# A new order of the input units in a two-layer GLA, convolution, attention and expert step

## The diff under test

The units come in the order latent, A, B, Q, K, CQ, V, G. TensorE puts the gate logits between the two halves of A, the running sums behind B, and the rotation and the norms of the latents at and inside V. ScalarE's and VectorE's lists are reordered with them: the exponentials of the decays now stand ahead of the copy of Q and the rounding of CQ, the copy of CQ behind both exponentials of the decayed keys. Tap 0 is taken while the projection runs, taps 1 to 3 after the latents' norms, and the later groups of taps have new bounds. Two buffers (`acc` and `sg`) change places in memory, and the load of the second expert waits for `gla_ready` in place of `conv_mixed`.

```diff
-WIN = [[(W_CKV, 160), (W_GF, 32)], [(W_Q, 256)], [(W_K, 256)], [(W_CQ, 256)],
-       [(W_A, 256)], [(W_B, 256)], [(W_V, 256)], [(W_G, 256)]]
-U_CKV, U_Q, U_K, U_CQ, U_A, U_B, U_V, U_G = range(8)
+WIN = [[(W_CKV, 160), (W_GF, 32)], [(W_A, 256)], [(W_B, 256)], [(W_Q, 256)],
+       [(W_K, 256)], [(W_CQ, 256)], [(W_V, 256)], [(W_G, 256)]]
+U_CKV, U_A, U_B, U_Q, U_K, U_CQ, U_V, U_G = range(8)
...
                 sp.wait_ge(*cvar_psum.at(l, 1))
-                sp.wait_ge(*conv_mixed.at(l, 2))
+                sp.wait_ge(*gla_ready.at(l, 1))
                 expert(1)
...
# ScalarE
                 input_hi(U_V)
                 for d in range(2):
                     act.wait_ge(*dk_ready.at(l, d + 1))
                     act.activation(kdec[:, d], kdec[:, d], ACT.Exp).then_inc(dke_ready.sem, 1)
-                act.wait_ge(*unit_done.at(l, win_at(U_B) + 1))
-                act.activation(th[:, :, :].rearrange("p m t -> p (m t)"), B[4][:, :], ACT.Tanh, scale=0.5).then_inc(th_ready.sem, 1)
+                act.wait_ge(*unit_done.at(l, win_at(U_CQ) + 1))
+                act.activation(raw_c[:, 1:3, :].rearrange("p m t -> p (m t)"), B[5][:, :], ACT.Copy).then_inc(copied.sem, 1)
                 input_hi(U_G)
+                act.wait_ge(*copied.at(l, COPIED_CQ))
+                act.activation(sq_c[:, :, :], raw_c[:, :, :], ACT.Square).then_inc(csq_ready.sem, 1)
...
# TensorE
-                input_unit(U_Q, B[6])
-
+                pe.wait_ge(*winlo_ready.at(l, U_A))
+                input_products(B[3][:, 0:T], U_A, 0)
...
-                input_unit(U_K, B[7])
-                input_unit(U_CQ, B[5])
+                input_products(B[3][:, T:2 * T], U_A, 1).then_inc(unit_done.sem, 1)
+                input_unit(U_B, B[4])
...
-                input_unit(U_A, B[3])
+                input_unit(U_Q, B[6])
+                input_unit(U_K, B[7])
+                input_unit(U_CQ, B[5])
...
# VectorE
                 decayed_keys(0)
+                dve.wait_ge(*glu_ready.at(l, 1))
+                taps(0, 1)
                 input_lo(U_G)
+                decayed_keys(1)
...
-                taps(0, 3)
+                taps(4, 6)
                 masked(0)
-                taps(3, 12)
+                taps(6, 13)
...
-                taps(12, 16)
+                taps(13, 16)
...
-                taps(16, 21)
+                taps(16, 23)
...
-                taps(21, 28)
+                taps(23, 30)
...
-                taps(28, CONV_K)
+                taps(30, CONV_K)
```

More of the change, by code:

```diff
@@ L297, in build @@
             kp = ms("kp", [P, HEADS_M * KEYS])
-            acc = ms("acc", [P, 2, NS, N])
+            sg = ms("sg", [P, PAIRS, T])
             raw_c = ms("raw_c", [P, 3, T])
@@ L308, in build @@
             vS = ms("vS", [P, NS, 256])
-            sg = ms("sg", [P, PAIRS, T])
             la = ms("la", [P, NS, 512])
@@ L315, in build @@
             kdec = ms("kdec", [P, 2, NS * PAIRS, NB, N])
+            acc = ms("acc", [P, 2, NS, N])
         Ks = kp[0:QK, :].rearrange("p (h n) -> p h n", n=KEYS)
@@ L646, in _ @@
                 pool.wait_ge(*kde_ready.at(l, 1))
+                pool.wait_ge(*copied.at(l, COPIED_K))
                 pool.tensor_tensor(kd[:, :, :, :], kd[:, :, :, :],
@@ L755, in _ @@
                 first_norm(l)
-                input_hi(U_K)
+                input_hi(U_B)
                 def modulation(g, bank):
@@ L767, in _ @@
                 act.activation(gfb[0:2 * RANK, :], B[1][QK:P, T:2 * T], ACT.Copy).then_inc(copied.sem, 1)
[L768 to L771, removed]
                 act.wait_ge(*u_ready.at(l, 1))
@@ L775, in _ @@
                 act.activation(u1[:, :, :], u1[:, :, :], ACT.Ln, bias=1.0).then_inc(sp_ready.sem, 1)
[L776 to L782, removed]
+                input_hi(U_Q)
+                act.wait_ge(*unit_done.at(l, win_at(U_B) + 1))
+                act.activation(th[:, :, :].rearrange("p m t -> p (m t)"), B[4][:, :], ACT.Tanh, scale=0.5).then_inc(th_ready.sem, 1)
                 for d in range(2):
@@ L786, in _ @@
                     act.activation(bS[:, d, :, :].rearrange("p c t -> p (c t)"), B[2 * d][:, :], ACT.Copy).then_inc(b_copied.sem, 1)
[L787 to L792, removed]
+                input_hi(U_K)
                 act.wait_ge(*b_copied.at(l, 2))
@@ L800, in _ @@
                 ins.then_inc(kde_ready.sem, 1)
+                act.wait_ge(*unit_done.at(l, win_at(U_Q) + 1))
+                act.activation(qT[:, :, :, :].rearrange("p s r t -> p r s t"),
+                               B[6][:, :].rearrange("p (r s t) -> p r s t", r=2, s=2), ACT.Copy, scale=DK ** -0.5).then_inc(copied.sem, 1)
+                input_hi(U_CQ)
+                act.wait_ge(*par_landed.at(l, 0))
+                act.activation(ckvn[:, N:2 * N], cckv, ACT.Copy).then_inc(ctxT_copied.sem, 1)
+                act.activation(kr[NOPE:QK, N:2 * N], ckr[NOPE:QK, :], ACT.Copy).then_inc(ctxT_copied.sem, 1)
                 act.wait_ge(*dq_ready.at(l, 1))
                 act.activation(qd[:, :, :, :], qd[:, :, :, :], ACT.Exp).then_inc(dqe_ready.sem, 1)
+                act.wait_ge(*unit_done.at(l, win_at(U_K) + 1))
+                act.activation(kT[:, :, :, :].rearrange("p s r t -> p r s t"),
+                               B[7][:, :].rearrange("p (r s t) -> p r s t", r=2, s=2), ACT.Copy).then_inc(copied.sem, 1)
                 input_hi(U_V)
@@ L1069, in _ @@
                 pe.matmul(B[5][NOPE:QK, 2 * N:3 * N], rot, kr[NOPE:QK, 2 * N:3 * N], start=True, stop=True).then_inc(rot_psum.sem, 1)
[L1071 to L1077, removed]
                 pe.wait_ge(*winlo_ready.at(l, U_V))
@@ L1082, in _ @@
                     ins = input_products(B[0][:, s * T:s * T + T], U_V, None, s)
+                    if s == 0:
+                        pe.wait_ge(*csq_ready.at(l, 1))
+                        pe.wait_ge(*copied.at(l, COPIED_CKV))
+                        pe.matmul(B[1][:, 0:T], ones, sq_c[:, 0, :], start=True, stop=True)
+                        for m in range(2):
+                            ins = pe.matmul(B[1][:, T:2 * T], ones, sq_c[:, 1 + m, :], start=(m == 0), stop=(m == 1))
+                        ins.then_inc(cms_psum.sem, 1)
                 ins.then_inc(unit_done.sem, 1)
@@ L1563, in _ @@
                 first_norm(l)
-                input_lo(U_K)
+                input_lo(U_B)
                 def modulation(g, bank):
@@ L1586, in _ @@
                 ins.then_inc(u_ready.sem, 1)
-                input_lo(U_CQ)
                 dve.wait_ge(*sp_ready.at(l, 1))
                 dve.tensor_tensor(la[:, :, :], la[:, :, :], u1[:, :, :], ALU.subtract).then_inc(la_ready.sem, 1)
-                input_lo(U_A)
-                input_lo(U_B)
+                input_lo(U_Q)
+                dve.wait_ge(*unit_done.at(l, win_at(U_A) + 1))
+                dve.wait_ge(*th_ready.at(l, 1))
+                dve.scalar_tensor_tensor(zp[:, 0, :, PAD:PAD + N], th[:, 0, :].rearrange("p (s t) -> p s t", s=2), 1.0,
+                                         B[3][:, 0:T].rearrange("p (s t) -> p s t", s=2), ALU.add, ALU.mult)
+                dve.scalar_tensor_tensor(zp[:, 1, :, PAD:PAD + N], th[:, 1, :].rearrange("p (s t) -> p s t", s=2), 1.0,
+                                         B[3][:, T:2 * T].rearrange("p (s t) -> p s t", s=2), ALU.add, ALU.mult).then_inc(glu_ready.sem, 1)
                 dve.wait_ge(*b_copied.at(l, 2))
@@ L1603, in _ @@
                 dve.tensor_scalar(qd[:, :, :, :], qd[:, :, :, :], CLAMP, None, ALU.min).then_inc(dq_ready.sem, 1)
[L1604 to L1654, removed]
@@ L1666, in taps, with key_decays @@
                         link(ins)
+                def key_decays(d):
+                    ref = BLK // 2 - 1 + d
+                    cum = bS[:, d].rearrange("p c (i t) -> p c i t", t=BLK)
+                    link(dve.tensor_tensor(kdec[:, d], cum[:, :, :, ref:ref + 1].broadcast_to([P, C, NB, N]),
+                                           bS[:, d].unsqueeze(2).broadcast_to([P, C, NB, N]), ALU.subtract))
+                    dve.tensor_scalar(kdec[:, d], kdec[:, d], CLAMP, None, ALU.min).then_inc(dk_ready.sem, 1)
@@ new lines, in _, with decayed_keys @@
+                kflat = kT[:, :, :, :].rearrange("p s r t -> p (s r) t")
+                def decayed_keys(d):
+                    dve.wait_ge(*dke_ready.at(l, d + 1))
+                    dve.tensor_tensor(kdec[:, d], kdec[:, d], kflat.unsqueeze(2).broadcast_to([P, C, NB, N]), ALU.mult).then_inc(kt_ready.sem, 1)
+                input_lo(U_K)
+                key_decays(0)
+                input_lo(U_CQ)
+                key_decays(1)
+                input_lo(U_V)
+                dve.wait_ge(*copied.at(l, COPIED_Q))
@@ new lines, in _ @@
+                dve.wait_ge(*qxe_ready.at(l, 1))
+                dve.tensor_tensor(qx[:, :, :, :], qx[:, :, :, :], qT[:, 1:2, :, :].broadcast_to([P, 2, PAIRS, N]), ALU.mult).then_inc(qx_ready.sem, 1)
+                dve.wait_ge(*dqe_ready.at(l, 1))
```

(26 more changed lines are left out.)

## The program it belongs to

```
m = silu(cond) @ ada_w + ada_b            # six modulation vectors per layer
h = rms_norm(x) * (1 + sc1) + sh1
q, k, v, g, gf, gb, u_conv, cq, ckv, krope = h @ w_in, split     # 1984 columns
# GLA: per-channel decay log_sigmoid(gate), both directions
o_gla  = rms_norm(scan_fwd(q, k, v) + scan_bwd(q, k, v)) * silu(g)
# convolution: a * sigmoid(b), 31 taps per channel, layer norm, silu
o_conv = silu(layer_norm(conv31(a * sigmoid(b)) + conv_b))
# latent attention
o_mla  = softmax(scale * q_up(rms_norm(cq)) @ k_up(rms_norm(ckv))) @ v_up(rms_norm(ckv))
x = x + g1 * (concat(o_gla, o_conv, o_mla) @ w_out)
x = x + g2 * experts(modulate(x))         # 32 experts, top 2
```

## Baseline

| what | before |
|---|---|
| median of the runs | 915.58 us |
| the profiled execution, its own time | 916.67 us |
| its span | 914.9 us |
| TensorE busy | 833.9 us (91%) |
| VectorE busy | 416.7 us (46%) |
| ScalarE busy | 327.9 us (36%) |
| the chain that ended last | PE 77%, DMA 11%, DVE 7%, ACT 3% |
| TensorE waiting for `Qs` of VectorE (L973) | 6.1 us in 2 waits |
| TensorE waiting for expert weights (L1349) | 7.9 us and 6.2 us |

### One profiled run, no edit

How to read it: one execution, slowest core, us unless ns; L and a number is a source line. 1 busy time by engine, 2 the same in 40 slices (tenths; PEclk the granted TensorE clock), 3 DMA queues, 4 the chain that set the end, 5 groups by cost and what they waited for, 6 DMA issues and landing times.

```text
span 914.9 us, 20453 instructions
## 1 busy us (share of the span) xinstructions
PE 833.9 (91%) x8812; PEld 570.8 (62%) x8812; DVE 416.7 (46%) x889; ACT 327.9 (36%) x722; POOL 137.9 (15%) x140
## 2 busy tenths in 40 slices
PE   4799999997959999999979998998699999999996
PEld 2299656865626666655555985677556666666554
DVE  1349988255303322323264797952543232323225
ACT  2457217142313233322245842442333223323222
POOL 0000100000302231324200002000012222222320
PEclk9799989999979999999998998999799999999998
DMA  9963945949999999999953477364489999999971
GB/s 375 419 223 139 381 184 219 381 171 389 424 417 415 414 412 413 416 412 412 388 225 138 138 276 272 145 271 162 174 347 385 395 416 410 415 416 410 399 278 47
DMA packets 66857, 291.00 MB, mean 318 GB/s; under 512 B 22084, under 2 KB 22564, under 8 KB 40656
## 3 DMA queue, kind: packets, MB, share of 16 engines
q1 hardware_dynamic: 47216, 279.28, 75.7%
q0 software_dynamic: 17728, 9.84, 3.6%
q10 hardware_dynamic: 1824, 0.58, 0.3%
HBM read 376.22 MB, written 1.47 MB: 413 GB/s over the span
## 4 chain that ended last, share of the span: by engine, by line
PE 77%; DMA 11%; DVE 7%; ACT 3%; SPq 1%; issue 1%; ACTq 0%; DVEq 0%
PE bank L1349 16%; PE bank L1021 9%; PE bank L1380 8%; PE bank L1392 7%; PE bank L1258 6%; DMA ring<-in_moe_w 5%; PE bank L1319 5%; PE bank L1360 5%; PE bank L973 4%; DMA later<-in_moe_w 3%; DMA ada<-in_ada 3%; PE bank L1139 2%; PE bank L1041 1%; PE bank L1422 1%; PE bank L1042 1%; PE bank L1162 1%
## 5 line engine op out<-in xcount | busy, mean ns | idle before, releaser
L1891 DVE TENSOR_TENSOR hid<-bank,act 128x64 f32<-128x64 f32 x94 | 21.1, 225 | 253.1 <-ACT act L931 253.1
L923 ACT ACTIVATE part<-bank 128x256 f32<-128x256 f32 x94 | 36.1, 384 | 186.5 <-PE bank L1349 186.3
L1392 PE MATMUL bank<-sT,hT 128*128 128x256 f32 (+1 forms) x384 | 101.8, 392 | 0.0
L1349 PE MATMUL bank<-later,hg 128*32 128x256 f32 x1536 | 94.5, 387 | 7.7 <-DMA later<-in_moe_w 6.2
L1349 PE MATMUL bank<-ring,hg 128*32 128x256 f32 x1472 | 90.3, 386 | 11.0 <-DMA ring<-in_moe_w 7.9
L1883 DVE COPY hT<-bank 32x256 f32<-32x256 f32 x188 | 78.0, 415 | 5.8 <-PE bank L1380 2.5
L1349 PEld LDWEIGHTS bank<-later,hg 128*32 128x32 f32 x1536 | 45.8, 111 | 44.2 <-issue 11.2
L1349 PEld LDWEIGHTS bank<-ring,hg 128*32 128x32 f32 x1472 | 44.3, 111 | 46.5 <-issue 12.2
L916 ACT ACTIVATE hT<-bank 32x256 f32<-32x256 f32 x188 | 70.9, 377 | 6.6 <-PE bank L1380 3.1
L1360 PEld LDWEIGHTS bank<-cst,part 128*128 128x128 f32 x376 | 49.3, 191 | 38.3 <-ACT part L923 25.9
L668 POOL DMA_INDIRECT ring<-in_moe_w,row_up x28 | 28.3, 1010 | 294.4 <-DVE row_down L1828 224.2
(11 more groups left out here) (310 smaller groups left out, 1420.9 us busy)
## 6 DMA issues: line engine op xcount, KB each, us to landing
later<-in_moe_w SPq DMA_DIRECT2D x96, 1024.0 KB, 11.3
ring<-in_moe_w SPq DMA_DIRECT2D x96, 1024.0 KB, 11.4
ring<-in_ada SPq DMA_DIRECT2D x40, 1024.0 KB, 7.8
ring<-in_win SPq DMA_DIRECT2D x14, 1024.0 KB, 9.1
ada<-in_ada SPq DMA_DIRECT2D x8, 1024.0 KB, 15.2
ring<-in_wout SPq DMA_DIRECT2D x8, 1024.0 KB, 7.1
ops<-in_ops POOLq DMA_DIRECT2D x2, 1616.5 KB, 14.0
ring<-in_win_ckv SPq DMA_DIRECT2D x2, 768.0 KB, 8.6
```

The costliest lines, as they stand in the source:

```text
L923: act.activation(part[:, par, :], B[4][:, 0:256], ACT.Copy).then_inc(part_ready.sem, 1)
L1349: ins = pe.matmul(B[4][CAP * c:CAP * c + CAP, 0:256], hg[:, buf, k + c % 2, c0:c0 + CAP], w[c // 2][:, (k + c % 2) * 256:(k + c % 2) * 256 ...
L1392: ins = pe.matmul(B[r][:, j * T:j * T + T], yS[rows, q % 2, (2 * r + j) * P:(2 * r + j + 1) * P], sT[rows, q % 2, :], start=(q == 0 and j ...
```

## A guess before measuring

The prediction took TensorE to bound the projection, its units already gapless, so the new order could not shorten it. Two layers times 1.6 us of added delays gave 3.2 us: 918.8 us, 80% range 915.3 to 921.8.

## Measured

The kernel now needs 0.59% more time.

The changed kernel takes 921.57 us (median of 13 runs, 918.58 to 924.71) where the kernel before takes 915.84 us in the same sessions. The ratio is 1.0059, 95% interval 1.0042 to 1.0076: slower by about 5.4 us.

The account below looks back on a forecast made before the run.

Parts of the forecast that it names:

- late softmax: Mixing part: seven taps instead of five before the row maxima start exponentials 1.8 us later; about 1.0 us per layer reaches the path.
- late copy: Projection, ahead of V: the copy of CQ, behind both exponentials of the decayed keys, delays the rotation; 0.6 us per layer.
- early taps and the earlier load don't shorten the path: Convolution and second expert's load: the convolution's end isn't seen releasing TensorE, and the queue's next fetch waits for the output projection.
- the convolution's end would be ready at the same time: Convolution: taps saved at the end leave it ready at the same time as before, because its other work starts later.
- The stated way to the other side: Mixing part's end waits more for convolution or second expert: 1.8 us per layer back, about 912 us; faster by over 0.3%: 0.13.

## Afterwards

### Why the prediction was right in its direction and short in its size

The forecast was 918.8 us, slower; the kernel took 921.57, inside the stated range of 915.3 to 921.8, near its upper end. The sum was two layers times a late softmax of 1.0 us and a late copy of 0.6 us. The softmax cost more, a part that the granted clock takes was left out, and the late copy can't be seen in the time; so it is partly luck that the errors left the time inside the range.

**The main cause, as foreseen: seven taps instead of five ahead of the row maxima.** In the changed kernel with only the last taps' bounds put back, the time is 916.3 us, 0.9991 of before (0.9978 to 1.0004), against 921.57 us, 1.0059 of before, with the change as it is. In the kernel before with only these bounds moved to those of the change, it is 919.38 us, 1.0040 of before (1.0027 to 1.0053). So this part alone is enough for a loss, and without it there is none. VectorE stays as busy as it was (416.7 us before, 416.3 after); the two taps were only brought from a place where TensorE didn't wait for them to one where the softmax did.

**The mis-sized term: about 1.0 us per layer from the late softmax.** It measured 1.45 and 1.89 us in the two layers. Both are the growth of the stretch from the third modulation product's end to the output projection, 36.20 and 36.21 us before, 37.65 and 38.10 after. The forecast took the 1.8 us by which exponentials start late (1.83 measured from that product's end in the second layer) and credited 0.89 us, ScalarE's idle time ahead of one copy. That was the slack of one join. A second ran over VectorE, in two rows of the timelines of the kernel before, second layer (VectorE's and TensorE's):

```profile
592.11 1.23 DVE L1709 TENSOR_TENSOR pr<-pr,mx_s 128x1024 f32<-128x1024 f32 x1
...
593.81 1.04 PE L1211 MATMUL bank<-cst,pr 128*128 128x128 f32 x8
```

The first normalised probabilities were ready at 593.34 us and TensorE began to transpose them at 593.81, so there were 0.47 us. After, they are ready at 601.60 and TensorE takes them at 601.65. The delay that gets through is 1.83 less 0.47, about 1.4 us. That is nearly the first layer's 1.45, where the slack was 0.47 us too; the second layer's 1.89 holds 0.4 us more.

**Left out: the clock that the longer standstill costs.** In the second layer TensorE now stands 1.3 us for the copy and 0.4 us for the probabilities, and its granted clock falls, which is where the 0.4 us go. Two windows of the kernel after, second layer (us; busy time and instructions of TensorE, its weight loads, VectorE, ScalarE and GpSimd; granted clock, DMA share, GB/s):

```profile
598.96:601.96 3.00, 1.26 (x17) 0.54 (x10) 2.57 (x5) 1.78 (x8) 0.00 (x0) 1.00 1.00 412
601.96:604.96 3.00, 3.00 (x12) 1.85 (x10) 2.96 (x5) 2.31 (x3) 0.00 (x0) 0.53 0.55 227
```

The same two windows, counted back from the output projection, in the changed kernel with the last taps put back:

```profile
591.32:594.32 3.00, 2.50 (x49) 1.26 (x38) 2.55 (x5) 1.97 (x8) 0.00 (x0) 1.00 0.67 216
594.32:597.32 3.00, 3.00 (x21) 2.28 (x22) 2.96 (x4) 2.16 (x3) 0.00 (x0) 1.00 1.00 415
```

In the first window of each, TensorE is busy 1.26 us against 2.50, and in the second the granted clock is 0.53, near the lower level of 1.2 GHz, against 1.00, 2.4 GHz. The transposes of the probabilities, from which ScalarE copies, then run slowly: the first eight take 1.54 us after and 1.04 before. The Trainium skill, page "TensorE: Matmul & The Clock Gate", section "What's actually happening", says that the array's clock is gated between these two frequencies by how busy it has recently been; the two sets of windows agree with it.

The clock takes its share a second time in the first layer's experts. With seven taps ahead of the maxima, the same 32 matmuls that gather the experts' tokens took 6.30 to 6.57 us in all four kernels that have them so, and 5.58 or 5.59 in all four that have five: 0.7 to 1.0 us that the lists of instructions don't show. Windows from VectorE's preparation to the gather in the kernel after:

```profile
209.40:211.40 2.00, 0.00 (x0) 0.00 (x0) 1.71 (x11) 0.00 (x0) 0.00 (x0) 0.55 0.92 377
211.40:213.40 2.00, 2.00 (x9) 2.00 (x10) 0.00 (x0) 0.00 (x0) 0.00 (x0) 0.50 0.99 391
213.40:215.40 2.00, 2.00 (x11) 2.00 (x10) 0.69 (x1) 0.12 (x1) 0.00 (x0) 0.50 1.03 428
```

and with the last taps put back:

```profile
208.39:210.39 2.00, 0.00 (x1) 0.00 (x1) 1.70 (x11) 0.00 (x0) 0.00 (x0) 1.00 0.96 369
210.39:212.39 2.00, 2.00 (x9) 2.00 (x10) 0.00 (x0) 0.00 (x0) 0.00 (x0) 0.51 0.97 383
212.39:214.39 2.00, 2.00 (x14) 2.00 (x13) 0.69 (x1) 0.22 (x1) 0.00 (x0) 0.64 1.05 436
```

TensorE stands idle in both first windows, but the clock is low already in one and still full in the other, and it comes back to full correspondingly later in the gather. That this shift follows from the moved standstill before it is argued; that it comes with the seven taps in four kernels of four is shown, with one profiled execution of each.

In the second layer's experts the clock gives as well as takes. Of the kernel before, the router's product and the gather:

```profile
641.28 6.45 PE bank L1285 x16
...
657.29 5.55 PE bank L1319 x32
```

and of the kernel after:

```profile
649.62 5.30 PE bank L1284 x16
...
664.48 6.69 PE bank L1318 x32
```

The granted clock over the product is 0.55 before and 0.68 after, over the gather 0.69 and 0.56. So this layer's first expert product comes 57.99 us behind the output projection before and 57.97 after, and nothing is lost there.

**The second delay: the copy of CQ behind two exponentials.** It is there as foreseen: 0.93 us per layer between the first unit and the third modulation product (69.64 to 70.57), of which TensorE's wait for the copy is 0.91 us; the forecast had put 0.6 on it. But it isn't seen in the time. The changed kernel with the taps put back has this standstill in full and is no slower than before (0.9991). Part of it is taken back by the third modulation product right behind, whose length varies from 5.35 to 6.60 us between profiles: from the first unit to that product's end the kernels with the standstill take 0.4 us more than those in the old order, on average of the profiles. Moving the rotation into V took 0.53 us per layer out of the stretch, the product grew by as much, and the time, 921.62 us and 1.0050 of before, can't be told from the 1.0059 of the change as it is.

**The statement that early taps and the earlier load don't shorten the path** isn't contradicted, and for the load isn't settled to better than 1.5 us: with the load put back alone, the changed kernel took 921.09 us (1.0043 of before against 1.0059), with the taps put back too 916.37 (1.0007 against 0.9991). The first pair says that the earlier load costs, the second that it pays, and the intervals overlap in both. That the convolution's end would be ready at the same time held: 29.4 us behind the third modulation product in both kernels. The stated way to the other side, 912 us, needed that end or the load on the path, and neither was seen there.

**What stays open.** By the ratios to before, the change as a whole loses 0.59%, or 5.4 us, and the taps' bounds alone, in the old order, 0.40%, or 3.7 us. The intervals of the two losses, 1.0042 to 1.0076 and 1.0027 to 1.0053, overlap, so a contribution of the new order to the loss is neither shown nor excluded. The profiles suggest where the smaller loss could come from: with the bounds alone moved, the second layer's router product takes 5.31 us and its gather 5.38, so the first expert product comes 56.67 us behind the output projection, 1.3 us sooner than before and than with the whole change. That is one execution of one kernel. The sum of the shown parts for the profiled execution of the change is 1.45 and 1.89 us in the two layers and 0.7 us in the first layer's gather, 4.1 us. The rest of the loss isn't assigned; the standstill ahead of V and the product behind it together add 0.05 and 0.80 us to the two layers of that execution.

### What to carry to other kernels

Where an engine's fixed list holds work that fits anywhere (here 31 taps), count how long the list takes up to the next thing another engine waits for: two taps too many ahead of it cost TensorE 1.5 to 1.9 us, though VectorE was busy under half of the time. Slack is the smallest of all joins that follow, over every engine, and not the idle time of the one that the profile names first: here 0.47 us and not 0.89. Work that is moved off one wait lands ahead of another, and the price is set where the engines' lists meet again.

### What the runs showed of the hardware that was not expected

TensorE standing for 1.7 us in place of 0.5 let the granted clock fall to 0.53 in the 3 us behind it. It doesn't always: in the first layer of the changed kernel, and in the second layer of the kernel with only the second expert's load put back, the clock stayed at 1.00 there, and the stretch from the third modulation product's end to the output projection took 37.65 and 37.66 us where the other layers with seven taps took 38.05 to 38.10. In both, the third modulation product had been the shortest, 5.35 us. So here the late softmax costs 1.45 us by itself and some 0.4 us more by the clock. And some 50 us further on, the late softmax changed the time of the same matmuls through the clock: the first layer's 32 gather matmuls took 0.7 to 1.0 us longer in all four kernels that had it. In the second layer the direction wasn't the same for all. The router's 16 matmuls took 5.30 or 5.31 us in place of 6.25 to 6.45 in all four; the gather took 6.63 to 6.75 us in three of them and 5.38 in the fourth, in place of 5.47 to 5.55.
